# Starting large tiles at multiples of 256 bytes, and constant products ahead of two stage barriers, in a decoder layer on one core

## What was changed

Large tiles (1024 bytes per partition or more) now start at a multiple of 256 bytes, counted from the program's first tile; the spare bytes go in front of them and are reckoned from a running sum of what has been taken. The rule of 32 spare bytes is gone. TensorE's program gets two more calls of `spin`: 6 products after the values' last tile and 30 after the experts' last down product, both the last thing that TensorE does before the stage's barrier. `spin` itself is not changed:

```diff
@@ -151,9 +151,11 @@
 
 class Scope:
 
+    taken, ROW = 0, 256
+
 
     def __init__(self, nc, name):
-        self.nc, self.name, self.ctx, self.sems = nc, name, ExitStack(), []
+        self.nc, self.name, self.ctx, self.sems, self.base = nc, name, ExitStack(), [], Scope.taken
 
     def __enter__(self):
         self.ctx.__enter__()
@@ -165,15 +167,16 @@
             self.nc.all_engine_barrier()
             self.nc.clear_and_free_semaphores(self.sems)
             self.nc.all_engine_barrier()
+        Scope.taken = self.base
         return self.ctx.__exit__(*a)
 
     def sb(self, name, shape, dt=F32):
-
-        tile = self.ctx.enter_context(self.nc.sbuf_tensor(f"{self.name}_{name}", shape, dt))
-        used = math.prod(shape[1:]) * (2 if dt is BF16 else 4)
-        if 0 < used % 64 <= 32:
-            self.ctx.enter_context(self.nc.sbuf_tensor(f"{self.name}_{name}_fill", [P, 8], F32))
-        return tile
+        size = -(-math.prod(shape[1:]) * (2 if dt is BF16 else 4) // 32) * 32
+        fill = -Scope.taken % self.ROW if size >= 1024 else 0
+        if fill:
+            self.ctx.enter_context(self.nc.sbuf_tensor(f"{self.name}_{name}_fill", [P, fill // 4], F32))
+        Scope.taken += fill + size
+        return self.ctx.enter_context(self.nc.sbuf_tensor(f"{self.name}_{name}", shape, dt))
 
     def ps(self, name, shape, dt=F32):
         return self.ctx.enter_context(self.nc.psum_tensor(f"{self.name}_{name}", shape, dt))
@@ -957,6 +960,7 @@
                                 pe.wait_ge(T["min_taken"], len(listed) - 3)
                                 nc.tensor.transpose(ring[len(listed) % 4][0:3 * NT, 0:P], mx0[:, 0:3 * NT], ident
                                                     ).then_inc(T["min_turned"], 1)
+                spin(nc, ring[0], K, 6)
 
 
 CAUSAL, NEAR, BLOCKS, FOX = "causal", "near", "blocks", "fox"
@@ -2348,6 +2352,7 @@
 
                 turns(pe, 2, end, turn)
                 down(end)
+                spin(nc, ps_g[:, 0, :], K, 30)
 
 
 def stage_finish(nc, a, K, T, out):
@@ -2694,6 +2699,7 @@
         "y": nc.dram_tensor("y_rows", [TILES * P, D], F32).ap(),
     }
     K = {}
+    Scope.taken = 0
     with Scope(nc, "all") as outer:
 
         T["stored"] = [outer.sem(f"stored{i}") for i in range(2)]
```

## The program it belongs to

```python
# x: (1, 1024, 1024) float32
h = x
hn = _rmsnorm(h, g_mix[i])
proj = hn @ w_in[i]                                   # queries, keys, values, gates of both head groups
...
o_nsa = _nsa_mixer(q_nsa, ...)                        # compressed, selected and sliding-window branches, 8 heads
o_fox = _fox_mixer(fh(q_b), fh(k_b), fh(v_b), f_b + b_forget[i])   # causal, forget bias, 8 heads
mixed = jnp.concatenate([_rmsnorm(o_nsa, beta_nsa[i]), _rmsnorm(o_fox, beta_fox[i])], axis=-1)
h = h + mixed @ w_out[i]
u = _rmsnorm(h, g_ffn[i])
h = h + _hier_moe(u, ...)                             # 16 experts, two of them for each token
v_ple = _rmsnorm(h, g_ple[i])
gate = jax.nn.sigmoid(v_ple @ w_ple_gate[i] + b_ple_gate[i])
h = h + gate * (p[i] @ w_ple_proj[i])
return _rmsnorm(h, g_final)
...
# one expert, in _hier_moe
hid = jax.nn.silu(u @ w_gate_e[e]) * (u @ w_up_e[e])
y = y + combine[..., e:e + 1] * (hid @ w_down_e[e])
```

## Baseline

| | us |
|---|---|
| median of 3 runs | 1461.89 |
| lowest, highest | 1449.14, 1464.17 |
| the profiled execution's own time | 1452.9 |
| its span in the trace | 1451.2 |
| TensorE busy, of the span | 1351.5 (93%) |
| VectorE busy | 773.9 (53%) |
| ScalarE busy | 619.8 (43%) |
| mean granted clock of TensorE | 0.965 |

### One profiled run, no edit

The page is one execution under the profiler, slowest core; times in us unless marked ns, Lnnn a source line. Parts: engine busy times, 40 slices in busy tenths (PEclk is TensorE's granted clock), DMA queues, the critical chain, the costliest instruction groups (busy, mean ns, idle before and its releaser), DMA issues. The chain is left out here.

```text
span 1451.2 us, 23331 instructions
## 1 busy us (share of the span) xinstructions
PE 1351.5 (93%) x7609; PEld 1133.5 (78%) x7610; DVE 773.9 (53%) x1575; ACT 619.8 (43%) x938; POOL 192.2 (13%) x219
## 2 busy tenths in 40 slices
PE   5899999989999999999889986999999999948996
PEld 4688888988888888888778864788888888837775
DVE  5734112646555554445353336678655767846762
ACT  5312111224333334444542213578644767845542
POOL 2100000115222123343000000000000000001100
PEclk9999999989999999999999977999999999969999
DMA  7233332122100111553232219699976979784411
GB/s 262 75 111 84 102 92 87 43 72 50 24 23 23 38 45 46 133 124 69 66 112 88 94 51 356 238 345 411 358 260 246 351 314 348 312 313 143 164 69 44
DMA packets 110994, 224.37 MB, mean 155 GB/s; under 512 B 17469, under 2 KB 44461, under 8 KB 110910
## 3 DMA queue, kind: packets, MB, share of 16 engines
q1 hardware_dynamic: 96694, 180.90, 36.7%
q0 software_dynamic: 10272, 30.57, 5.9%
q10 hardware_dynamic: 3944, 11.81, 2.2%
HBM read 178.66 MB, written 36.24 MB: 148 GB/s over the span
## 5 line engine op out<-in xcount | busy, mean ns | idle before, releaser
L1426 ACT ACTIVATE att_prob<-att_ps_s 128x512 f32<-128x512 f32 (+1 forms) x240 | 134.5, 561 | 240.0 <-PE att_ps_s L1356 200.0
L1471 DVE CUSTOM_DVE_ANT_0 att_ps_m<-att_ps_m,tok_maskb 128x128 f32<-128x128 f32 (+3 forms) x260 | 111.0, 474 | 140.7 <-PE att_ps_m L1303 137.7
L2097 DVE TENSOR_TENSOR exp_g_lo<-exp_g_raw,exp_g_hi 128x1024 fp32r<-128x1024 f32 x128 | 146.8, 1220 | 12.8 <-ACT exp_g_hi L2006 12.8
L1374 PE MATMUL att_ps_o<-tok_vsw,att_prob 128*128 128x65 f32 x1056 | 142.4, 277 | 0.8 <-DVEq L1515 0.5
L140 PE MATMUL moe_ps_g<-exp_g_hi,moe_xT_hi 128*128 128x512 f32 x336 | 136.2, 405 | 3.9 <-DVE exp_g_lo L2097 2.5
L1374 PEld LDWEIGHTS att_ps_o<-tok_vsw,att_prob 128*128 128x128 f32 x1056 | 134.5, 196 | 3.8 <-ACT att_prob L1426 1.0
L141 PE MATMUL moe_ps_g<-exp_g_lo,moe_xT_hi 128*128 128x512 f32 x336 | 134.4, 400 | 0.0
L142 PE MATMUL moe_ps_g<-exp_g_hi,moe_xT_lo 128*128 128x512 f32 x336 | 134.0, 399 | 0.0
L2006 ACT ACTIVATE exp_g_hi<-exp_g_raw 128x1024 fp32r<-128x1024 f32 x128 | 123.6, 1046 | 22.2 <-issue 11.5
L140 PE MATMUL prj_ps_w<-prj_hT_hi,att_w_hi 128*128 128x512 f32 x256 | 103.9, 406 | 5.4 <-ACT att_w_hi L492 2.1
L141 PE MATMUL prj_ps_w<-prj_hT_lo,att_w_hi 128*128 128x512 f32 x256 | 102.8, 402 | 0.0
(11 more groups left out here) (468 smaller groups left out, 2908.1 us busy)
## 6 DMA issues: line engine op xcount, KB each, us to landing
exp_g_raw<-in_w_gate_e SPq DMA_DIRECT2D x128, 256.0 KB, 5.1
exp_g_raw<-in_w_up_e SPq DMA_DIRECT2D x128, 256.0 KB, 5.9
exp_d_raw<-in_w_down_e SPq DMA_DIRECT2D x64, 512.0 KB, 7.7
y_rows<-moe_y ACTq DMA_DIRECT2D x21, 512.0 KB, 6.1
att_w_raw<-in_w_in SPq DMA_DIRECT2D x16, 512.0 KB, 3.7
att_w_raw<-feat SPq DMA_DIRECT2D x30, 256.0 KB, 5.1
feat<-att_w_out POOLq DMA_DIRECT2D x14, 512.0 KB, 2.9
y_rows<-moe_zeros SPq DMA_DIRECT2D x10, 512.0 KB, 10.9
```

The costliest lines, as they stand in the source:

```text
L1374: last = nc.tensor.matmul(ps_o[:, u % 2, (q % 4) * HV:(q % 4 + 1) * HV], prob[:, b % PT, at + (q - qa) * P:at + (q - qa + 1) * P], value(k ...
L1426: nc.scalar.activation(prob[:, b % PT, 0:w], ps_s[:, b % ST, 0:w], ACT.Exp, scale=-1.0).then_inc(expd, 1)
L1471: last = nc.vector.tensor_tensor_reduce(p[:, at:at + w], p[:, at:at + w], K["maskb"][:, mask_at:mask_at + w], 1.0, -2.0 * NEG, ALU.add, AL ...
L2097: nc.vector.tensor_tensor(g_lo[:, ch % GR], g_raw[:, ch], g_hi[:, ch % GR].bitcast(F32), ALU.subtract).then_inc(s_glo, 1)
```

## Measured

Change in run time: -1.1%.

The kernel takes 1441.73 us after the change (median of 4 executions, 1441.27 to 1443.11), against 1462.93 us before (4 executions). The ratio is 0.9891, 95% interval [0.9846, 0.9935]. The profiled execution went from 1452.9 us (span 1451.2) to 1443.1 us (span 1441.4), so the two traces differ by 9.8 us. That is less than the medians do, and the experiments say why.

What follows compares the result with a forecast made beforehand. The prediction took the kernel as bound by TensorE in most of its span. It summed 3 + 0 + 2.5, about 5.5 us off 1461.89, to 1456 us, range 1444 to 1466.

Steps and rivals of the forecast that it cites:

- Aligned tiles help only where transfers set the pace, 2.5 us.: Where DMA transfers set the pace, about 50 us of the span: aligned weight buffers give most of 5%, gaining 2.5 us.
- TensorE's reads may collide more with the transfers.: Experts' stage: aligned tiles make each of 1512 weight products 0.010 us longer, 15 us in all, 1477 us; slower, chance 0.06.
- The six constant products keep the clock through the barrier between values and attention, 3 us.: Values to attention: idle time falls to about 2.8 us, slow stretch from 10.5 to some 6 us, gaining 3 us.
- The thirty constant products between experts and finish bring 0 us.: Experts to finish: 7.5 us of idle time remain, above 5.14 us, so the finish still starts slow; gain 0 us.

## Afterwards

### Why the prediction was right in its direction, and where its steps missed

The prediction said 1456 us with a range of 1444 to 1466, and gave 0.12 to a gain over 1%. The kernel took 1441.73 us, below the range, and the ratio of 0.9891 is a gain of 1.1%, where a change within 1% had been given 0.82. Small and towards faster was right; the reason for it was not. The 5.5 us of the prediction came from the clock after a barrier (3) and from faster transfers (2.5), and the runs show neither.

**The main cause of the outcome** is the step between TensorE's weight products, which the change made 2% shorter by where it put their operands. Each float32 product of 512 columns at full clock started 232 to 233 ns after the one before in projection, mixing and experts, and 227 to 228 ns after it since the change. These stages hold 768, 384 and 1512 such products; 2664 times some 5.4 ns is 14 us. It is the places of the two operands that set it. In each product TensorE holds one operand and the other streams past it. With the experts' held tiles alone moved 64 bytes away from the address, modulo 256, that the streaming tiles have, the experts' products went back to 233.4 ns while the projection stayed at 227.0 ns, and the kernel took 1449.83 us. With all large tiles moved 64 bytes together, all stages kept 227 to 228 ns and the kernel took 1439.47 us. With the new places and none of the constant products it took 1440.18 us in one run of 6 executions. In another of 10 it took 1451.04 us, with the same steps but a mean granted clock of 0.960 instead of 0.966; at equal clock the two agree within 0.2 us, 13 us under the kernel before. Why the addresses act on the step is open.

**Aligned tiles help only where transfers set the pace, 2.5 us.** This step failed twice. The experts' weight buffers did not move onto multiples of 256 bytes but off them: the program's first tile lies 128 bytes past one, and the buffers went from rest 0 to rest 128. And the transfers gained nothing: the experts' gate weights landed 6.0 us after issue instead of 5.1 (5.2 in a second trace), and from 880 to 890 and 890 to 900 us, where the first experts' weights come in, 404 and 350 GB/s were moved instead of 405 and 377. The gain lay in the products of projection, mixing and experts, for which the prediction's sum had no term. The Trainium skill, page "DMA: Bandwidth & Descriptors", section "How a descriptor splits into AXI transactions", says that a descriptor that does not start on a 256-byte boundary begins its first transaction at the boundary below, and that the bytes fetched ahead of its start still cost beats of 32 bytes. The traces show little of it on the side where the weights land, the only one that moved: a 2048-byte packet of the experts' weights took 84 ns in the median on the boundary (before) and 84 ns off it (after), 89.0 and 90.7 ns in the mean.

**TensorE's reads may collide more with the transfers.** The prediction's way to a slower kernel named the right quantity, the step of the experts' products, with the wrong sign and the wrong partner. Before the change the step was 233.4 ns with no DMA packet in flight and 233.4 ns with 14 or more, so it was not the transfers. The Trainium skill, page "SBUF — State Buffer", section "SBUF: two separate sides", says that DMAs and engines cannot contend there; the trace agrees, by these two numbers. What the places act on is TensorE's two operands.

**The six constant products keep the clock through the barrier between values and attention, 3 us.** This step failed. They shrank the idle time from 4.07 to 2.77 us at next to no cost, and the first product of attention then took 0.47 us instead of 0.77; but without them it also took 0.47 us in one trace, after 4.08 us of idle time. In both the granted clock fell to 0.50 within a microsecond and stayed there for 17.1 us, against 10.2 us in the trace before. Attention began 3.1 us sooner, but that was not their doing: with the products and the old places it began at 314.4 us, against 314.2 before, and with the new places alone at 310.7 and 307.9. The lead was gone some 20 us into attention. The kernel before with both runs of constant products and the old places took 1455.47 us, ratio 1.0006 [0.9974, 1.0037].

**The thirty constant products between experts and finish bring 0 us.** This held. They left 9.29 us of idle time, more than the 7.5 us expected, and the finish began at a granted clock of 0.50, as it had before. The finish started 10.8 us sooner, but that is the lead of 12.5 us that the experts' end had, less 1.7 us that went to waiting for its last weights.

**The range** was too high for a further reason: it was counted from 1461.89 us, the median of three executions of the kernel before, where 27 others had a median of 1453.22; the traced one, at 1452.9, was near the usual. The kernel before spreads over 1447 to 1467 us, and its time goes with the mean granted clock of the execution, 1.23 us for each 0.001 over all kernels. The clock at the start of attention is a large part of that: in eight traces of the kernels tried it stayed low there for 10.2 to 40.9 us, and each microsecond cost 0.47 us. Of the 21 us between the medians of four executions, some 13 are the change; the rest lies within that spread, though the clock of those four executions before is not known.

### What to carry to other kernels

When weight products run back to back and their step is a few per cent longer than in another stage of the same kernel, compare the addresses of the held and the streaming tile modulo 256 (the operand that TensorE loads, and the one that passes it). Give both the same rest; which rest made no difference here (0, 128 and 192 were all fast). Take the address from the built program, since a running sum of sizes starts wherever the first tile lies. The gain is shown here for float32 products of 512 columns alone; in attention, whose commonest product has 65 columns, none was seen. And before a difference of 1% is put down to a change, see whether the clock's low stretches account for it: one execution's mean clock beside its time is enough.

### What the runs showed of the hardware

- A float32 product of 512 columns at full clock takes 227 ns from start to start when the held and the streaming tile have the same rest modulo 256 (0 and 0, 128 and 128, 192 and 192), 232.7 ns when they differ by 128 (projection and mixing), and 233.4 ns when they differ by 64 (experts). Modulo 512 the two differ by nothing in the changed kernel's projection and by 256 in its other stages, and all are fast. Why is open; other differences were not tried.
- The constant products (bf16, 512 columns, both operands in one tile) step by 216 ns: thirty in 6.65 us, the last of them 0.38 us long. The Trainium skill, page "TensorE: Matmul & The Clock Gate", section "Wait — 56ns, not 53.3ns?", gives 215.7 ns for 512 columns at full clock; the trace agrees for these, while the float32 products stay 11 ns above it at their best.
- At the start of attention TensorE runs at a granted clock of 0.50 for a time that the kernel's text does not settle: the changed kernel without its constant products showed 30.7 us in one trace and 17.1 us in another. What ends the low stretch was not found.
